# Second layer of a two-block kernel: latents projected from the un-normalised stream while x is updated, gates' normalised input made later

## The edit

For the second layer (layer 0 stays as it was):

- While x is updated, ScalarE also rounds x times the gain (unscaled_upper, after each square), and VectorE makes the lower part (unscaled_lower) and adds up the squares of tiles 1 to 5 (add_square). The 8 sums on TensorE become 3 (added_squares), placed in the group ahead of its last tile (before_last).
- ckv, cq and kr are projected from this un-normalised stream. VectorE multiplies kr by the inverse root (rope_key), and the latents' sums of squares get the epsilon (add_latent), as in layer 0.
- The gates zb0 and zb1 leave their place behind kr and come after the first q and k jobs; the stream of weights is reordered to match, so that they lie between up2 and up3.
- h is no longer made ahead: VectorE makes two tiles of it ahead of each tail's rotation (late_tiles), in scratch tiles of craw, and ScalarE rounds them (ahead of the copy of that tail). The latents' upper parts are rounded by ScalarE too (latent_uppers).
- The copies of zb0 and zb1 come just ahead of attention without Silu; their Silus come after attention's first step.

```diff
 def layer_stream(l):
+    out, early = names("ckv", KVR) + names("cq", QR) + ["kr"], ["zb0", "zb1"]
+    out += names("uv", 2) + names("up", 3) + early + ["up3"] if l else early + names("uv", 2) + names("up", 4)
     out += ["zb2", "up4", "up5", "zb3", "up6", "up7"] + names("zb", LH)[4:]
...
# pe_program, group:
             for k in range(1, KT):
+                if k == KT - 1:
+                    before_last()
                 pe.wait_ge(*S.after(*key(k)))
...
# pe_program, layers:
             else:
-                group(S, C, W, names("ckv", KVR) + names("cq", QR)[:2], h, hkey)
-                full(S, C, W, "cq2", h, hkey)
+                group(S, C, W, names("ckv", KVR) + names("cq", QR)[:2], unscaled[1], lambda k: ("unscaled", k),
+                      before_last=lambda: added_squares(layers[0], C, "pre", raw[:, 1, :]))
+                full(S, C, W, "cq2", unscaled[1], None)
                 latent_sum("ckv", raw[:, 1, :])
-                full(S, C, W, "kr", h, None)
-            full(S, C, W, "zb0", h, None if l else hkey)
-            latent_sum("cq", raw[:, 0, :])
-            full(S, C, W, "zb1", h, None)
+                full(S, C, W, "kr", unscaled[1], None)
+                latent_sum("cq", raw[:, 0, :])
...
             for e in range(2):
                 up(18 + KVR * e, KVR, QR)
+            if l:
+                for name in ("zb0", "zb1"):
+                    full(S, C, W, name, h, hkey, release_=False)
...
             added_squares(S, C, "wo")
             if l < LAYERS - 1:
-                squares(S, C, c("ones"), KT)
                 continue
...
# act_program:
+            def latent_uppers(a, tiles):
+                for k in range(a, a + tiles):
+                    act.wait_ge(*S.after("c_scaled", k))
+                    nc.scalar.activation(y[:, k, 0, :], craw[:, k, :], ACT.Copy).then_inc(*S.mark("upper_rounded", ("c_upper", k)))
...
+                root(S, C, 1.0 / (P * KVR), alone=True, eps=False)
+                latent_uppers(QR, KVR)
+                next_job(S, C)
+                C.next("head")
+                root(S, C, 1.0 / (P * QR), alone=True, eps=False)
+                latent_uppers(0, QR)
             for g in range(2):
                 for b in range(TB):
                     take(S, C, v2[:, b, g * 512:g * 512 + 512], keys_=[("values_ready",)], block=b)
             for t in range(LH // 2):
+                for k in (2 * t, 2 * t + 1) if l else ():
+                    act.wait_ge(*S.after("h_scaled", k))
+                    nc.scalar.activation(h[:, k, 0, :], craw[:, k % 4, :], ACT.Copy).then_inc(*S.mark("upper_rounded", ("h_rounded", k)))
                 take_head()
...
+            for t in range(2 if l else 0):
+                take(S, C, b_gate(t), keys_=[("b_raw", t)])
...
-            silus = []
+            silus = [1] if l else []
...
             if l < LAYERS - 1:
-                squares(S, C, [(x[:, k, :], ("x", k)) for k in range(KT)], 1.0 / DM)
+                def early_layer(i):
+                    unscaled_upper(1, i)
+                    if i == 1:
+                        feed(plans.get(("released", C.n["job"]), 0) + RING)
+                plans["squares_at", (l, "pre")] = C.n["sq"]
+                squares(S, C, [(x[:, k, :], ("x", k)) for k in range(KT)], 1.0 / DM, behind=early_layer)
...
# dve_program:
+            def late_tiles(t):
+                for k in (2 * t, 2 * t + 1):
+                    link(S, scaled(craw[:, k % 4, :], x[:, k, :], lc(l, "pre", k), inv[1]), ("h_scaled", k))
+                for k in (2 * t, 2 * t + 1):
+                    dve.wait_ge(*S.after("h_rounded", k))
+                    link(S, nc.vector.tensor_tensor(h[:, k, 1, :], craw[:, k % 4, :], h[:, k, 0, :].bitcast(FP32), ALU.subtract),
+                         ("h", k))
...
             for t in range(LH // 2):
                 C.next("job")
                 n = C.next("head")
+                if l:
+                    late_tiles(t)
                 rotate(S, C, n, qr[:, t, :], ("tails_ready",))
...
                 step(S, nc.vector.tensor_tensor(x[:, d, :], x[:, d, :], mixed[:, d, :], ALU.add), ("x", d), ("std_used", m))
+                if l < LAYERS - 1 and d:
+                    add_square(S, m + 1, "pre", d - 1, raw[:, 1, :])
+                    unscaled_lower(1, d - 1)
             if l < LAYERS - 1:
-                inv = next_norm(S, C)
+                unscaled_lower(1, KT - 1)
+                inv = next_norm(S, C, into=gate[:, 0, :])
```

More of the change, by code:

```diff
@@ L952, in pe_program @@
             S = layers[l]
[L953 removed]
+            W.enter(LAYER[l], NF + l * NL)
             hkey = lambda k: ("h", k)
@@ L1519, in act_program @@
                 nc.scalar.activation(b_gate(0), b_gate(0), ACT.Silu).then_inc(*S.mark("taken", ("silu", "b", 0)))
-            for t in range(1 if l == 0 else 0, 2):
-                take(S, C, b_gate(t), ACT.Silu, keys_=[("silu", "b", t)])
+                take(S, C, b_gate(1), ACT.Silu, keys_=[("silu", "b", 1)])
+            else:
+                root(S, C, 1.0 / (P * KVR), alone=True, eps=False)
+                latent_uppers(QR, KVR)
+                next_job(S, C)
+                C.next("head")
+                root(S, C, 1.0 / (P * QR), alone=True, eps=False)
+                latent_uppers(0, QR)
             for g in range(2):
```

91 lines of the change are left out of this document (47 added, 44 removed).

## The computation

```python
for l in range(2):
    h = rmsnorm(x, pre_norm_g[l])
    u, v, z_a, c_q, c_kv, k_rope, z_b, x_c, z_c, g_a, g_b, g_c = split(h @ w_in[l])
    q  = rmsnorm(c_q, q_norm_g) @ w_uq          # 384 -> 8 heads of 128 + 64 rotated
    kv = rmsnorm(c_kv, kv_norm_g) @ w_ukv       # 256 -> 8 heads of 128 keys + 128 values
    k_rope = rope(k_rope); q_rope = rope(q_rope)
    y_b = attention(q, kv, k_rope) * silu(z_b)  # chunk mask
    ...                                          # branches a and c, gates, merge
    x = x + rmsnorm(merged @ w_out, post_norm_g)
```

## The kernel as it stood

| what | us |
|---|---|
| median of 3 runs (lowest, highest) | 2273.18 (2272.34, 2275.34) |
| the profiled execution, its own time | 2274.53 |
| its span in the profile | 2272.7 |
| TensorE busy | 2183.1 (96% of the span) |
| VectorE, ScalarE, GpSimd busy | 1205.5, 936.7, 1161.4 |
| mean granted TensorE clock over the span | 0.987 |

### Profiler output for the unedited kernel

One profiled execution on the slowest core, in us unless ns is written; L12 is line 12 of the kernel. 1 busy time (PEld: TensorE's weight loads), 2 busy tenths in 40 slices (PEclk: granted clock), 3 DMA queues, 4 the chain that ended last, 5 costly groups with the idle time before them and its releaser, 6 DMA issues.

```text
span 2272.7 us, 27363 instructions
## 1 busy us (share of the span) xinstructions
PE 2183.1 (96%) x9962; PEld 1687.2 (74%) x9962; DVE 1205.5 (53%) x1851; ACT 936.7 (41%) x1585; POOL 1161.4 (51%) x1360
## 2 busy tenths in 40 slices
PE   6999999999899999999999999799999999999998
PEld 4775577765587668888887888576678888877886
DVE  7967875458578341053147843564420432297642
ACT  4546643356454542232234623344532322237322
POOL 4562246642176225565566666263145665575852
PEclk8999999999999999999999999899999999999999
DMA  3232123321132114333232233121133232332321
GB/s 144 75 94 64 38 84 93 94 74 38 29 111 83 56 38 130 102 93 93 84 106 89 84 111 99 51 90 59 38 102 102 93 100 86 93 103 75 113 91 65
DMA packets 53126, 191.31 MB, mean 84 GB/s; under 512 B 6016, under 2 KB 6528, under 8 KB 52480
## 3 DMA queue, kind: packets, MB, share of 16 engines
q1 hardware_dynamic: 51696, 184.31, 26.0%
q10 hardware_dynamic: 1296, 5.24, 0.6%
HBM read 187.43 MB, written 2.10 MB: 83 GB/s over the span
## 4 chain that ended last, share of the span: by engine, by line
PE 76%; DVE 15%; ACT 4%; issue 2%; POOL 1%; DMA 1%; SPq 0%; DVEq 0%; ACTq 0%
PE proj L558 19%; PE proj L560 19%; PE proj L559 19%; PE score L554 4%; PE proj L554 3%; PE stat L554 3%; PE mix L554 2%; DVE small L1834 2%; PE turned L554 2%; PE score L558 1%; POOL lower L510 1%; PE score L559 1%; PE score L560 1%; DVE tmp L1705 1%; DVE prob L1823 1%
## 5 line engine op out<-in xcount | busy, mean ns | idle before, releaser
L510 POOL TENSOR_TENSOR lower<-raw_ring,upper 128x256 fp32r<-128x256 f32 x1340 | 1145.2, 889 | 1057.1 <-ACT upper L1196 1056.9
L558 PE MATMUL proj<-h,upper 128*128 128x512 f32 x1408 | 571.4, 406 | 8.1 <-DVE h L1710 2.6
L1196 ACT ACTIVATE upper<-raw_ring 128x1024 fp32r<-128x1024 f32 x335 | 350.7, 1057 | 541.0 <-PE proj L558 284.5
L560 PE MATMUL proj<-h,lower 128*128 128x512 f32 x1408 | 550.2, 391 | 0.0
L559 PE MATMUL proj<-h,upper 128*128 128x512 f32 x1408 | 549.3, 390 | 0.0
L558 PEld LDWEIGHTS proj<-h,upper 128*128 128x128 f32 x1408 | 265.2, 188 | 69.9 <-issue 8.4
L560 PEld LDWEIGHTS proj<-h,lower 128*128 128x128 f32 x1408 | 264.6, 188 | 56.8
L559 PEld LDWEIGHTS proj<-h,upper 128*128 128x128 f32 x1408 | 265.3, 188 | 52.2 <-issue 3.6
L558 PE MATMUL proj<-y,upper 128*128 128x512 f32 x586 | 232.1, 396 | 9.1 <-ACT qk L1298 6.1
L560 PE MATMUL proj<-y,lower 128*128 128x512 f32 x586 | 229.4, 391 | 0.0
L559 PE MATMUL proj<-y,upper 128*128 128x512 f32 x586 | 229.2, 391 | 0.0
(11 more groups left out here) (472 smaller groups left out, 3508.9 us busy)
## 6 DMA issues: line engine op xcount, KB each, us to landing
raw_ring<-stream SPq DMA_DIRECT2D x335, 512.0 KB, 3.5
landing<-stream SPq DMA_DIRECT2D x5, 512.0 KB, 9.3
x<-x_in SPq DMA_DIRECT2D x4, 512.0 KB, 6.0
rows<-rows_in ACTq DMA_DIRECT2D x2, 1024.0 KB, 5.3
out<-x SPq DMA_DIRECT2D x8, 256.0 KB, 2.0
memraw<-mem_in SPq DMA_DIRECT2D x1, 1024.0 KB, 12.6
memraw<-mem_in ACTq DMA_DIRECT2D x1, 1024.0 KB, 4.8
rot<-tables_in ACTq DMA_DIRECT2D x2, 512.0 KB, 3.8
```

The lines of the kernel that those rows point to most:

```text
L510: ins = nc.gpsimd.tensor_tensor(lower[:, p % RING, a:b], slot_source(p)[:, a:b], upper[:, p % RING, a:b].bitcast(FP32), ALU.subtract)
L558: first_ = nc.tensor.matmul(o, lhsT[0], rhs[0], start=start, stop=False)
L560: return first_, nc.tensor.matmul(o, lhsT[1], rhs[0], start=False, stop=stop)
L1196: nc.scalar.activation(upper[:, p % RING, :], slot_source(p), ACT.Copy).then_inc(split_upper, 1)
```

## A guess before measuring

TensorE's stream was the bound; in this stage TensorE first waits for x and its norm, and VectorE ends just late. 8.8 + 5.2 + 1.0 + 0.9 = 15.9 us on 2274.5 gave 2290.4, or 2289 against the median; range 2279 to 2295.

## On the chip

The edit cost 0.81% of the run time.

The changed kernel takes 2292.26 us (median of 4 runs, 2289.38 to 2295.42) against 2272.76 of the kernel before (median of 4): the ratio is 1.0081, with a 95% interval of 1.0069 to 1.0094. It is slower, by 19.5 us in the medians; 2289 had been forecast.

A forecast was written before the change was run, and what follows sets the result against it.

The forecast's parts named there:

- Early start: Second layer's first projections: group starts near 1449.5, 15.7 us earlier, ends near 1477.6; ckv's root 9.8 us earlier, at 1491.3.
- VectorE's chain: From ckv's inverse to the fourth tail's copy: 44.1 us with the added work for h, copy at 1536.4.
- TensorE behind it: After the last tail: q, k, then zb0 and zb1 uncovered; attention starts 10.5 us later, at 1554.4; net +8.8.
- Weight slots: Attention's second pair: three slots rounded ahead of one copy, the third waiting for a DMA, delay the first gate product; +5.2.
- Clock behind that hole and Silus: Start of attention: low clock after the wait for weights, 1.0 us; two table loads and Silus after its first step, 0.9.
- Rival (e): Attention's first step: table loads and Silus exposed in full, 2.8 us more, time 2292; chance 0.03.
- (a): Stage before attention: the 9.8 us lead is kept as h's operations fit VectorE's waits, time 2264; chance 0.08.
- (b): Stage before attention: every VectorE operation at 0.72, no low clock, slots hidden; no change, 2275.7; chance 0.08.
- (c): Attention's second pair: the slots are hidden but VectorE's chain is as laid out, time 2283; chance 0.15.
- (d): Second layer's first projections: no early start, TensorE waits for all of x, time 2299; chance 0.04.

The follow-up runs named there:

- r4: Kernel before with the early start alone; normalised h, gate projections, weight order, latents' split and Silus as in the first layer; 2276.56 us, ratio 1.0016.
- r6: r1 with ckv's root taken by ScalarE behind the third latent and VectorE's inverse ahead of cq's sums; 2285.09 us, ratio 1.0051.
- r12: r11 with the values' copies ahead of cq's upper parts and one late pair of h ahead of each of three rotations; 2275.16 us, ratio 1.0002.
- r1: Changed kernel with the weight slots in the second layer's second pair fed one a step instead of three at once; 2285.83 us, ratio 1.0061.
- r13: Early start with zb0 and zb1 back behind kr, taken from the un-normalised stream, half of h left until attention; 2276.82 us, ratio 1.0011 to the kernel before.
- r2_rotfirst: Changed kernel with all rotations ahead of the late tiles and ScalarE's roundings of h between copies of q and k; 2288.57 us, ratio 1.0070.
- r9_move: Kernel before with zb0 and zb1 moved behind the first q and k, weight slots spread; 2278.33 us, ratio 1.0016.
- r7: r1 with the Silus of the first two gates taken ahead of attention; 2285.68 us, ratio 1.0046.
- r8_all: Changed kernel with spread slots, early ckv root, Silus before attention and h's work spread over VectorE's waits; 2274.45 us, ratio 1.0001.
- r3: Changed kernel with spread weight slots and all rotations ahead of the late tiles together; 2285.50 us, ratio 1.0057.
- r10: r8_all with one h tile ahead of the root, ckv's lower parts before cq's sum, last pair before the third rotation; 2275.48 us, ratio 0.9997.
- r11: r10 with cq's sum moved into uv0, ckv's sum into cq2, ckv's rounding earlier and a second table load removed; 2275.51 us, ratio 1.0001.

## Looking back

### Why the prediction was right

*Early start.* Right in its times: the group's first product at 1449.17 (1449.5 forecast), cq2 free to start near 1478 (1477.6), ckv's root at 1491.98 (1491.3). What the forecast did not ask is what this lead is worth by itself; r4 says: nothing, since VectorE has to make h and the latents in any order.

*VectorE's chain.* The forecast laid out 44.1 us from ckv's inverse to the fourth tail's copy and put that copy at 1536.4; its inverse began at 1493.18 and the copy came at 1536.64, 43.5 us, without a hole of over 2 us. The turns of the first three tails (from out craw to out craw above) took 8.98, 5.98 and 5.98; 8.5, 6.0 and 6.0 were forecast, the short ones for a GpSimd without a slot, and it had none from 1521.05 to 1536.81. r6 and r12 show that an earlier start does not move the end, since the row grows with it (47.9 us in r1, 54.0 and 55.9). That VectorE's work in the row is the limit fits all runs, but r13, which was to take work out of it, did not settle it.

*TensorE behind it.* Attention's first score came at 1555.5; 1554.4 was forecast. This term (+8.8 with what it gives back) measures 10.5: the first score 12.1 us later against the stage's start (1555.52 − 1442.53 against 1543.86 − 1442.96), less the 1.6 us that attention's beginning, now at full clock, is faster (2.83 from the first score to the second pair, 4.46 before).

*Weight slots.* +5.2 was the term; the stretch is 12.01 instead of 6.98, +5.0, and the third slot's wait for a DMA is the mechanism as described. r1 took it away.

*Clock behind that hole and Silus.* These two terms (1.0 and 0.9) do not show in the sum: the rest is 717.2 against 717.4. The first came nevertheless, and something else hid it. Mean granted clock in two stretches of the rest, which holds the same wait of 2.60 to 2.62 us for a copy of q (1602.52 in the earlier trace rows) in each kernel:

| kernel | first 10 us of the rest | the 15 us from 40 us into the rest | rest, us |
|---|---|---|---|
| before | 1.00 | 0.89 | 717.4 |
| after | 0.86 | 1.00 | 717.2 |
| r2_rotfirst | 0.83 | 0.89 | 718.7 |
| r9_move | 1.00 | 1.00 | 715.8 |

Behind the hole the clock fell, and by these rows that is worth 1.4 us (0.14 of 10 us in which TensorE was busy throughout). But behind the wait of 2.62 it stayed at 1.00 in the changed kernel and fell in the kernel before, which gives 1.6 back (0.11 of 15). The forecast did not see the second, and that the two cancel is luck. r2_rotfirst, which has both, pays 1.3 more than the kernel before. The Silus (0.9) were covered by the wait for weights that the same forecast had already counted; without this wait they cost 1.5 (r1, r7). Rival (e), which priced them in full and gave 2292, meets the measured median by accident. Between load and Silu the row shows nothing (1571.92 + 1.28 is 1573.20, the Silu starts at 1573.21); the Trainium skill (ScalarE: Activation LUTs, What ACT_TABLE_LOAD costs) has a switch at about 2.66 us with its drain, and this trace does not agree.

*The sum.* 15.9 was forecast over the profiled execution; 8.8 + 5.2 + 1.0 + 0.9 became 10.5 + 5.0 − 0.2 = 15.3, where the −0.2 is the clock's 1.4 less 1.6. So two errors, +1.7 in the first term and −2.1 in the last two, nearly cancel; the two large terms have the mechanism that was described. The other rivals fell: the lead was not kept (a), the chain did not run all at 0.72 (b), the slots were not hidden (c), and the early start took place (d). A slip in (b) changes nothing: from a copy at 1530.9 its own terms put attention 2.8 us later, not 3.3.

### What to carry to other kernels

An engine that gets its operands earlier gains only if the engine behind it has room: before paying for an early start, add up the work of each engine from the moved point to the next place where all meet, here VectorE's h, latents and rotations. Work that is moved off such a stage must not stand as a rounding or a wait in front of copies that another engine needs, since in-order engines pass on every wait. Where several waits stand one behind the other, price them with the earlier ones in place: a cost that lies under another wait is not a cost until that one is mended.

### What had not been expected

A stage with stalls costs more than its stalls. Where TensorE waited 2.7 to 6.8 us at a time, its granted clock over the whole window was low although it worked for two thirds of it: 0.72 from 1513 to 1543 in the changed kernel (busy for 20.6 of 30 us), 0.74 from 1490 to 1510 in r8_all (13.3 of 20), where the kernel before has 1.00.

Ten arrangements of the change's work (the changed kernel, r1 to r3, r6 to r8 and r10 to r12) gave stages from 112.4 to 127.8 us, and the four best end within 0.03% of the kernel before. From r8 to r12 a wait that was taken away came back at another place (the longest were 6.75, 7.74, 5.54 and 3.40 us), until VectorE had 2.5 us of holes left in its row.

The granted clock moves a trace by as much as the effects looked for in the last runs. In all 14 traces TensorE waits 2.60 to 2.62 us for the same copy of q behind the stage; over the 15 us from 40 us into the rest the granted clock was 0.89 in ten of them and 1.00 in four (the changed kernel, r9, r10 and r11). With 1.00 and no other low stretch the rest is 715.8 to 715.9, with 0.89 it is 717.2 or more. What decides between the two is not shown here, and with one trace of each kernel it is not shown either whether it would be the same in the next execution.
